# A decoder layer's ConvFFN: a wait of TensorE for the convolution bases ahead of the down products

**Trace summary.** How to read it: one execution, slowest core, us unless ns; L and a number is a source line. 1 busy time by engine, 2 the same in 40 slices (tenths; PEclk the granted TensorE clock), 3 DMA queues, 4 the chain that set the end, 5 groups by cost and what they waited for, 6 DMA issues and landing times.

```text
span 343.0 us, 5250 instructions; the slowest of 8 cores (338.5 to 343.0 us)
## 1 busy us (share of the span) xinstructions
PE 311.2 (91%) x1903; PEld 275.7 (80%) x1903; DVE 231.1 (67%) x442; ACT 149.2 (44%) x344; POOL 54.4 (16%) x42
## 2 busy tenths in 40 slices
PE   0389998979999579999997899999999999999995
PEld 0167886858998467888887799999999999999993
DVE  0669429777573999999594125998685665464655
ACT  4343328542244756765543215535243242434350
POOL 2000000000000830000000001996281700000001
PEclk9999899879889969999999889888888888889988
DMA  6999994994719446556799999999999699990001
GB/s 189 323 326 334 342 318 163 270 334 174 228 61 290 163 161 182 171 171 204 210 337 310 342 336 336 319 332 307 358 340 332 222 267 347 335 346 2 2 0 61
DMA packets 24072, 84.46 MB, mean 246 GB/s; under 512 B 2672, under 2 KB 3696, under 8 KB 24048
## 3 DMA queue, kind: packets, MB, share of 16 engines
q1 hardware_dynamic: 24048, 84.14, 75.6%
HBM read 83.60 MB, written 0.52 MB: 245 GB/s over the span
## 4 chain that ended last, share of the span: by engine, by line
PE 72%; DVE 14%; DMA 7%; issue 3%; SPq 2%; ACT 1%; DVEq 0%; ACTq 0%
PE ps L1187 28%; PE ps L1171 11%; PE ps L1432 10%; DMA ring<-w 7%; PE ps L1196 5%; DVE ring L791 5%; PE ps L1198 5%; PE ps L1197 5%; PE ps L1271 1%; DVE x_lo L822 1%; PE ps L1442 1%; DVE wv_lo L815 1%; PE ps L1254 1%; SPq L439 1%; SPq L418 1%
## 5 line engine op out<-in xcount | busy, mean ns | idle before, releaser
L1187 PEld LDWEIGHTS ps<-h,ring 128*128 128x128 f32 x672 | 91.8, 217 | 1.6
L1187 PE MATMUL ps<-h,ring 128*128 128x132 f32 x672 | 92.0, 304 | 0.0
L791 DVE SCALAR_TENSOR_TENSOR ring<-ring,c_row 128x1024 f32<-128x1024 f32 x38 | 47.6, 1280 | 11.5 <-DMA ring<-w 11.5
L1196 PE MATMUL ps<-wk_hi,x_hi 128*128 128x512 f32 x64 | 29.1, 454 | 13.7 <-DVE wk_lo L809 12.8
L1113 DVE SCALAR_TENSOR_TENSOR cgate<-ps,params,cgate 128x128 f32<-128x128 f32 x44 | 15.4, 350 | 33.9 <-ACT cgate L750 33.1
L750 ACT ACTIVATE cgate<-ps,params 128x128 f32<-128x128 f32 x22 | 10.1, 457 | 62.5 <-PE ps L1187 59.8
L1135 DVE TENSOR_TENSOR wd_lo<-ring,wd_hi 128x1024 fp32r<-128x1024 f32 x22 | 29.6, 1348 | 3.4 <-ACT wd_hi L767 3.4
L501 POOL TENSOR_TENSOR ring<-ring,c_act 128x1024 f32<-128x1024 f32 x8 | 17.2, 2148 | 89.9 <-DVE h L1093 89.9
L1196 PE MATMUL ps<-wv_hi,x_hi 128*128 128x512 f32 x64 | 27.1, 424 | 3.5 <-DVE wv_lo L815 1.9
L1196 PEld LDWEIGHTS ps<-wk_hi,x_hi 128*128 128x128 f32 x64 | 13.8, 215 | 18.8 <-DVE wk_lo L809 14.0
L1197 PE MATMUL ps<-wk_lo,x_hi 128*128 128x512 f32 x64 | 27.6, 431 | 0.0
(11 more groups left out here) (169 smaller groups left out, 565.0 us busy)
## 6 DMA issues: line engine op xcount, KB each, us to landing
ring<-w SPq DMA_DIRECT2D x124, 512.0 KB, 13.7
x_raw<-xb SPq DMA_DIRECT2D x8, 512.0 KB, 9.2
ring<-xr SPq DMA_DIRECT2D x5, 512.0 KB, 7.6
w_key<-w SPq DMA_DIRECT2D x4, 512.0 KB, 15.5
w_value<-w SPq DMA_DIRECT2D x4, 512.0 KB, 16.9
w_u<-w SPq DMA_DIRECT2D x4, 512.0 KB, 6.4
rows<-xr SPq DMA_DIRECT2D x3, 512.0 KB, 8.8
rows<-w SPq DMA_DIRECT2D x2, 512.0 KB, 9.4
```

What stands on the lines that cost most here:

```text
L791: v_.scalar_tensor_tensor(out=src, in0=src, scalar=1.0, in1=c_row, op0=ALU.mult, op1=ALU.mult, accum_out=mod_sum[:, n:n + 1]).then_inc(s_a ...
L1187: mm = t_.matmul(dst, raw(chunk, k), moving(k), start=(k == 0), stop=(k == KT - 1))
L1196: t_.matmul(dst, hi, w_hi[:, k, :], start=(k == 0), stop=False)
```

**Starting point.**

| | before |
|---|---|
| time, median of three runs | 324.05 us |
| span of the profiled execution, slowest core | 343.0 us |
| spans of the eight cores | 338.5 to 343.0 us |
| granted TensorE clock, mean of each core | 0.887 to 0.897 |
| TensorE matmul busy | 311.2 us (91%) |
| VectorE busy | 231.1 us (67%) |
| ScalarE busy | 149.2 us (44%) |
| the chain that ended last | TensorE 72%, VectorE 14%, DMA 7% |

**Reference program.**

```python
D_MODEL, SEQ, D_FF, CONV_WIDTH = 1024, 1024, 2816, 3
...
h2 = modulate(rmsnorm(x, norm2_g[l]), shift2, scale2)
up = jnp.einsum('bsd,df->bsf', h2, w_up[l])              # 1024 x 5632, gate and value halves
up = causal_depthwise_conv(up, conv_w[l], conv_b[l])     # three taps along the sequence, and a bias
gate, val = jnp.split(up, 2, axis=-1)
ffn = jnp.einsum('bsf,fd->bsd', jax.nn.silu(gate) * val, w_down[l])
x = x + gate2[:, None, :] * ffn
```

**Change tried.** TensorE gets one more wait in each round of the FFN loop from tile 2 on: ahead of `down(f - 2)` it waits until ScalarE has written the bases of the gate bank and of the value bank of tile `f`. The last two tiles' down products, after the loop, have no such wait. Nothing else is changed: operations, buffers, transfers and the order on each engine are those of before.

```diff
             for f in range(1, FT):
                 up(f, 0)
                 up(f, 1)
                 if f >= DOWN_LAG:
+                    pe.wait_ge(s_cbase, 2 * f + 2)
                     down(f - DOWN_LAG)
```

**Outcome.** Change in run time: +6.9%.

The changed kernel takes 347.14 us (median of four runs) against 324.53 us (median of four) for the kernel before: slower, with a ratio of 1.0688 (95% interval 1.0638 to 1.0739), or 22.6 us. The prediction was 333 us, 321 to 342 us.

A forecast was written before the change was run, and what follows sets the result against it. TensorE alone was taken to bound the kernel from 214 us on. Pauses of about 17.5 us gave 341.5 us at an unchanged clock; 8 to 9 us given back by the clock made it 333 us, range 321 to 342 us.

The forecast's parts named there:

- half of the loss given back by the clock: FFN stage: pauses of a seventh of the time may lift TensorE's clock from 0.81 for part of it, returning 8 to 9 us.
- The price of one pause, 0.83 us: Steady FFN tiles: TensorE stands still 0.37 + 0.46 us ahead of the down products, 20 times, 16.6 us.
- The first pause: First down products in the loop: ScalarE is behind there, so the wait costs about 1.8 us in place of 0.8.
- at an unchanged clock: Whole kernel: all pauses summed with nothing returned by the clock, about 17.5 us more, that is 341.5 us.
- the stage's bound: From 214 us to the end: TensorE alone, 5.90 us a tile, with no idle time between products.
- no transfer and no buffer would matter: FFN stage: nothing is removed, and transfers and VectorE have slack; no size given.
- the last pause: Last tile: pause partly free, as its down products wait for the tail of elementwise work anyway; no size given.
- 0.81 is a limit on load: FFN stage: TensorE's granted clock of 0.81 looks like a load limit narrowly exceeded; at 1.00 a tile takes 4.98 us.

**Why the prediction was wrong.**

The kernel before took 324.5 us and the changed one 347.1 us; 333 us had been forecast, slower, with half of the loss given back by the clock.

- **The main cause: TensorE stands still for ScalarE in every tile.** In the trace of the changed kernel TensorE waits 20 times for the value bank's base ahead of the down products, 16.9 us in all on the slowest core, where it had no idle time. At full clock (FFN weights set to zero, so that the limit on the clock doesn't act) the wait alone took the kernel from 327.7 to 346.2 us, 18.6 us by the medians and 19.7 us by the spans. A wait for the gate bank's base only, which is always met in time, cost nothing (342.6 against 342.0 us). The slowest core of the changed kernel's first trace adds up to the measured loss: from the first tile's up products to the second set of down products it took 25.3 us, 9.0 us more than the zero-weight kernel without the wait, and from there to the end of the down products 109.4 us, 14.2 us more. That is 23.2 us; 22.6 us were measured.

- **The price of one pause, 0.83 us, was right by luck.** It had been summed from 0.37 us ahead of the base and 0.46 us for it. The 0.37 us in the profile's row is ScalarE's idle time before the base, not its delay behind the products. The changed trace shows what the pause is: 0.55 us of idle for the base and its semaphores, and 0.27 us to fill the stream again (six down products in 1.66 us, not 1.38). With the wait put on TensorE's own value products, so that it drained and waited for no other engine, a tile took 0.34 us more at the clock of 0.81.

- **The first pause was sized at 1.8 us and is 2.7 to 6.4 us.** The forecast took the time from the end of the up products to the end of the base in a trace where these 64 products took 8.07 us, as the clock fell to 0.81 on the way. At full clock they take 7.20 us (zero-weight run), while the base, which stands behind ScalarE's and VectorE's work, ends 14.1 us after the start of the first tile's products in both kernels. TensorE therefore comes 0.9 us sooner and stands 2.7 us, as it did on six of the eight cores in the first trace of the changed kernel; on a second chip, on the four cores where the clock had fallen to 0.81 well before these products ended, the pause was 1.6 to 2.0 us, as forecast. On the other two cores, the slowest among them, it is 6.4 us: there VectorE's and GpSimd's passes over the weights lie side by side (VectorE's split of the down weights took 2.35 us, against 1.23 us on the six). That these passes slow each other is argued from the rows; no run separates them. On most cores TensorE's clock then fell to 0.50, which stretched what followed. With zeros as weights the first two waits cost 5.1 us, against 1.8 + 0.8 = 2.6 in the forecast.

- **The step that failed: "I take half of the loss as given back".** The mechanism is real. Where before is held at a clock of 0.81 the changed kernel's FFN runs at 1.00 and a tile takes 5.81 us against 5.91. On such chips the change cost 7 to 9 us (346.8 to 348.4 against 339.7 us), and the wait from tile 6 on 4 to 5 us out of 13.1 us put in. But it can't give back what was never taken. The forecast added a loss from a trace at 0.81 to a time of 324 us, and those two don't belong together. The sign stood on the page: span 343.0 us, time 324.05 us. The forecast passed over that difference, as if profiling had stretched the execution; every execution measured since took about 2 us more than its slowest span. A kernel of 324 us must run its FFN at close to full clock. From the first tile's products to the end the trace of before takes 133.2 us; with that, a span of 322 us would have the stage begin at 189 us, and in no trace does it begin before 198.8 us. With zero weights it takes 117.0 us, and the kernel 327.7 us. From 324 us nothing is there to be returned, and the sum "at an unchanged clock", 341.5 us, plus a first pause of its true size (0.9 to 4.6 us more idle than forecast, and 1.8 us for the products stretched at a clock of 0.50), is by this estimate 344 to 348 us.

- **Right in the forecast:** the stage's bound (TensorE with no idle time), that no transfer and no buffer would matter, that the last pause is at least partly free (it cost nothing), and that 0.81 is a limit on load; the run with zero weights showed that last point, with the clock at 1.00 under the same instructions.

What stays open: no trace of before at 324 us exists. That its FFN had a full clock is argued from its time, from the zero-weight run and from the changed kernel, which moves by 1 us only between the measurements (347.1 and 348.4 us) while before moves by 15 to 18 us. The changed kernel's trace of the first measurement bears it out: from 20 to 100 us, where the two kernels are the same, its cores were granted 0.96 to 1.00, against 0.87 to 0.91 in the first trace of before and 0.88 to 0.96 in all the others. So the limit hardly acted in that execution, and the trace of before was taken in another condition. Why the limit acted in the 340 us runs and not in those of 324 us, the chip or its neighbours, was not tried.

**What to carry to other kernels.**

Before adding a loss to a measured time, check that the trace is of that time: compare the span with the time and the granted clock with what the time implies. An engine that never waits pays for each new wait twice, for the idle time and for filling its stream again, and a wait at a place where its partner is still catching up can cost several times the steady price (2.7 to 6.4 us against 0.55 us of idle here). A pause under a load limit on the clock is partly free, so the same edit can cost 2% on one chip and 7% on another; give both.

**What the runs showed of the hardware that was not expected.**

- Before, with identical instructions, took 324.5 us in the first measurement and 342.0 and 339.7 us on the chips of the two groups of experiments. The changed kernel took 347.1 and 348.4 us.
- The clock of 0.81 goes with the data: 1.00 with zeros as the FFN's weights, TensorE equally busy and the transfers at 348 GB/s. It also ended with small pauses. With the wait from tile 6 on, a core had 0.81 always busy from 220 to 240 us and 1.00 about 90% busy from 280 to 300 us.
- After a pause of 1.9 to 6.4 us without a matmul the granted clock was 0.50 on most cores, that is 1.2 GHz, and on the slowest core it was back at 1.00 some 4 us after the products resumed. It is not a matter of the pause's length alone: on core 2 of the changed kernel, after 2.75 us, the clock stayed at 1.00 and the six down products took 1.65 us, where core 4 after 2.76 us fell to 0.50 and took 2.93 us. The Trainium skill, "TensorE: Matmul & The Clock Gate", section "What's actually happening", names 1.2 GHz as the clock of an idle TensorE; the rows of the cores that fell agree. The pauses of 0.55 us never did this.
